# Attention with unscaled probabilities: the inverse sums go through a product with the identity and meet the value product's result

### What is the reference?

```python
MLA_HEADS = 8; QK_HEAD_DIM = 96; V_HEAD_DIM = 64; Q_BLOCK = 128
def attend(q, k, v):
    s = jnp.einsum('bqhd,bkhd->bhqk', q, k, preferred_element_type=jnp.float32) * ATTN_SCALE
    p = jax.nn.softmax(s, axis=-1).astype(v.dtype)
    return jnp.einsum('bhqk,bkhd->bqhd', p, v)
...
def token_mixer(...):
    ...
    att_l = blocked_attend(q_l, k_all, v_all).reshape(b, l, MLA_OUT)      # 256 latent queries, 512 keys
    conv_l = gb_l * short_conv(gc_l * xv_l, conv_w)
    out_l = jnp.concatenate([att_l, conv_l], axis=-1) @ w_out
    if not ctx_out:                                                       # the last layer
        return out_l, None
    att_c = attend(q_c, k_c, v_c).reshape(hc.shape[0], hc.shape[1], MLA_OUT)   # 256 context queries and keys
    ...
```

### Which lines change?

The exponentials are turned and multiplied with the values as they are. VectorE takes the reciprocals of a pair's two sums in one instruction. Behind each value product, two more products per pair, with a head's 128 inverse sums repeated over 64 columns as weights and the identity as the moving operand, put the inverses into the next 128 columns of the same bank, one copy for each of the head's 64 rows. VectorE copies them to SBUF, multiplies the value product by them into SBUF, and splits the result as before.

```diff
+        attended_parts = arena[:, 42, :].rearrange("p (r k q) -> p r k q", r=2, k=2)
...
-                        pe.wait_ge(sem("prob"), seen(i) + m + 1)
+                        pe.wait_ge(sem("exp"), seen(i) + m + 1)
...
+                        pe.wait_ge(sem("sums_inverted"), seen(i) // 2 + r + 1)
+                        for s in range(2):
+                            inverse = small[:, 16 + (m - 1 + s) % 4:17 + (m - 1 + s) % 4]
+                            last = nc.tensor.matmul(bank[r % 2][VD * s:VD * s + VD, P:2 * P], inverse.broadcast_to([P, VD]), ident,
+                                                    start=True, stop=True, skip_group_check=True)
                         last.then_inc(sem("attend_sum"), 1)
...
+                        if n >= 4:
+                            act.wait_ge(sem("sums_inverted"), seen(i) // 2 + (n - 4) // 2 + 1)
                         nc.scalar.activation(probs[:, n % 3, 0:keys], bank[SCORE_BANKS[n % 3]][:, 0:keys], ACT.Exp,
...
-                    if 0 <= m < len(units):
-                        keys = units[m][2]
+                    if 0 <= m < len(units) and m % 2:
                         dve.wait_ge(sem("exp"), seen(i) + m + 1)
-                        own.link(nc.vector.reciprocal(small[:, 16 + m % 4:17 + m % 4], small[:, 8 + m % 4:9 + m % 4]))
-                        nc.vector.tensor_scalar(probs[:, m % 3, 0:keys], probs[:, m % 3, 0:keys], small[:, 16 + m % 4:17 + m % 4],
-                                                None, ALU.mult).then_inc(sem("prob"), 1)
+                        if m >= 5:
+                            dve.wait_ge(sem("attend_sum"), seen(i) // 2 + (m - 5) // 2 + 1)
+                        nc.vector.reciprocal(small[:, 16 + (m - 1) % 4:18 + (m - 1) % 4], small[:, 8 + (m - 1) % 4:10 + (m - 1) % 4])\
+                            .then_inc(sem("sums_inverted"), 1)
...
                         dve.wait_ge(sem("attend_sum"), seen(i) // 2 + m // 2 + 1)
-                        out_ = bank[m // 2 % 2][:, 0:P]
+                        numerator, inverse = (bank[m // 2 % 2][:, k * P:(k + 1) * P] for k in range(2))
+                        spread_, out_ = (attended_parts[:, m // 2 % 2, k, :] for k in range(2))
+                        own.link(nc.vector.tensor_copy(spread_, inverse))
+                        own.link(nc.vector.tensor_tensor(out_, numerator, spread_, ALU.mult))
                         high = h_hi[:, hd // 2, tc * P:(tc + 1) * P]
                         own.link(nc.vector.tensor_copy(high, out_))
                         nc.vector.tensor_tensor(h_lo[:, hd // 2, tc * P:(tc + 1) * P], out_, high.bitcast(F32),
```

### What did one profiled run look like?

The page is one execution under the profiler, slowest core; times in us unless marked ns, Lnnn a source line. Parts: engine busy times, 40 slices in busy tenths (PEclk is TensorE's granted clock), DMA queues, the critical chain, the costliest instruction groups (busy, mean ns, idle before and its releaser), DMA issues.

```text
span 2238.4 us, 29045 instructions
## 1 busy us (share of the span) xinstructions
PE 2145.0 (96%) x11464; PEld 1806.3 (81%) x11464; DVE 1507.0 (67%) x2610; ACT 867.0 (39%) x1465; POOL 127.7 (6%) x106
## 2 busy tenths in 40 slices
PE   6999999998999999999999999899999998889998
PEld 4788888874688888888888888679998888778888
DVE  3777778757577775656576556767556677658984
ACT  4422222425452222234322235455455355533233
POOL 1000000015000000000000000410010000010001
PEclk8999999999999999999999999999998999999999
DMA  7455545330135555535455553326554232024444
GB/s 284 155 189 196 200 174 209 120 102 33 57 123 195 191 188 198 195 125 178 165 199 195 186 187 105 122 95 226 178 196 147 95 113 95 1 96 152 156 145 149
DMA packets 61415, 342.11 MB, mean 153 GB/s; under 512 B 6624, under 2 KB 8672, under 8 KB 31584
## 3 DMA queue, kind: packets, MB, share of 16 engines
q1 hardware_dynamic: 60096, 338.56, 43.1%
q10 hardware_dynamic: 1184, 1.70, 0.3%
HBM read 339.19 MB, written 1.05 MB: 152 GB/s over the span
## 4 chain that ended last, share of the span: by engine, by line
PE 88%; DVE 7%; ACT 2%; issue 1%; DMA 1%; SPq 0%; ACTq 0%; DVEq 0%
PE bank L582 46%; PE bank L590 23%; PE bank L1103 7%; PE bank L656 3%; DVE w_lo L1662 1%; PE bank L670 1%; PE bank L911 1%; PE bank L932 1%; ACT w_hi L1149 1%; DVE arena L2140 1%; DMA arena<-sides_in 1%; PE bank L611 1%; DVE arena L2230 1%; PE bank L893 1%; DVE small L2057 1%
## 5 line engine op out<-in xcount | busy, mean ns | idle before, releaser
L1662 DVE TENSOR_TENSOR w_lo<-raw,w_hi 128x1024 fp32r<-128x1024 f32 (+1 forms) x389 | 469.2, 1207 | 504.7 <-ACT w_hi L1149 503.1
L1149 ACT ACTIVATE w_hi<-raw 128x1024 fp32r<-128x1024 f32 (+1 forms) x389 | 403.4, 1037 | 1009.6 <-PE bank L582 1002.8
L582 PE MATMUL bank<-hidden_hi,w_hi 128*128 128x512 f32 (+1 forms) x1392 | 492.0, 363 | 2.5 <-ACT w_hi L1149 2.5
L582 PE MATMUL bank<-hidden_lo,w_hi 128*128 128x512 f32 (+1 forms) x1392 | 491.8, 363 | 0.0
L582 PE MATMUL bank<-h_hi,w_hi 128*128 128x512 f32 (+1 forms) x1416 | 462.2, 343 | 6.2 <-ACT w_hi L1149 4.8
L582 PE MATMUL bank<-h_lo,w_hi 128*128 128x512 f32 (+1 forms) x1416 | 459.8, 342 | 0.0
L1695 DVE CUSTOM_DVE_ANT_0 scratch<-columns_raw,late,params 128x1024 f32<-128x1024 f32 x288 | 360.1, 1279 | 4.6 <-issue 4.3
L590 PE MATMUL bank<-hidden_hi,w_lo 128*128 128x512 f32 (+1 forms) x1392 | 308.7, 363 | 2.0 <-DVE w_lo L1662 2.0
L582 PEld LDWEIGHTS bank<-h_hi,w_hi 128*128 128x128 f32 x1416 | 270.2, 191 | 38.2 <-ACT w_hi L1149 4.0
L582 PEld LDWEIGHTS bank<-hidden_hi,w_hi 128*128 128x128 f32 x1392 | 263.3, 189 | 43.4 <-issue 2.9
L582 PEld LDWEIGHTS bank<-hidden_lo,w_hi 128*128 128x128 f32 x1392 | 263.3, 189 | 40.5
(11 more groups left out here) (305 smaller groups left out, 2003.3 us busy)
## 6 DMA issues: line engine op xcount, KB each, us to landing
raw<-stream SPq DMA_DIRECT2D x221, 1024.0 KB, 5.0
columns_raw<-columns_in SPq DMA_DIRECT2D x176, 512.0 KB, 3.7
arena<-sides_in SPq DMA_DIRECT2D x6, 1024.0 KB, 16.8
x<-x_in SPq DMA_DIRECT2D x1, 2048.0 KB, 10.1
late<-cond_in SPq DMA_DIRECT2D x2, 1024.0 KB, 4.9
columns_raw<-sides_in SPq DMA_DIRECT2D x1, 1024.0 KB, 24.6
late<-sides_in SPq DMA_DIRECT2D x1, 1024.0 KB, 26.5
x<-ctx_in ACTq DMA_DIRECT2D x1, 1024.0 KB, 5.6
```

Of the source, the lines that this page charges most:

```text
L582: last = nc.tensor.matmul(acc, w_hi[:, buffer, kc, :], v(first_chunk + kc), start=start and kc == n == 0, stop=False)
L1149: nc.scalar.activation(w_hi[:, buffer, 0:chunks, :], raw[at % RING][:, 0:chunks, sub * P:(sub + 1) * P], ACT.Copy)\
L1662: nc.vector.tensor_tensor(w_lo[:, buffer, 0:chunks, :], raw[at % RING][:, 0:chunks, sub * P:(sub + 1) * P], w_hi[:, buffer, 0:chunks, :].b ...
```

### How fast was the old version?

| What | Value |
| --- | --- |
| Time, median of 3 runs | 2234.64 us (2232.99 to 2236.86) |
| Profiled execution: its time, its span | 2240.21 us, 2238.4 us |
| Busy share of PE, DVE, ACT, POOL | 96%, 67%, 39%, 6% |
| Chain that ended last: PE, DVE, ACT | 88%, 7%, 2% |
| Layer 0, 520 to 534 us: granted TensorE clock, busy PE, DVE, ACT | 0.63; 11.01, 9.35, 7.10 us |
| Layer 0, 534 to 583.8 us: the same | 1.00; 43.92, 38.48, 30.75 us |
| Layer 1, 1443 to 1483 us: the same | 0.96; 35.43, 26.63, 23.30 us |

### What was predicted before the run?

The bound was a loop over pairs of units through TensorE, VectorE and ScalarE. Layer 1's 3.5 us and layer 0's 7.5 to 10 summed to 11 to 13.5, less about 2: predicted 2244 us, range 2238 to 2250.

### What happened to the run time?

Change in run time: +0.27%.

| | Time, median of all runs | Ratio to the kernel before, 95% interval |
| --- | --- | --- |
| before | 2234.60 us | |
| after | 2241.43 us | 1.0027, 1.0018 to 1.0035 |

The change costs 6.8 us by the medians. The profiled execution of after took 2239.56 us (span 2237.7), that of before 2240.21 (span 2238.4). These two spans must not be subtracted: the one execution of before that was profiled ran with a mean granted TensorE clock of 0.981, at 0.63 from 520 to 534 us, where the one of after shows 1.00 (1.00 is 2.4 GHz, and 0.63 is a mean of stretches at 1.2 and at 2.4 GHz). What can be compared are stretches at a granted clock of 1.00 in both.

A forecast was written before the change was run, and what follows sets the result against it.

The forecast's parts named there:

- the scaling is mostly off the loop: Attention stages: two reciprocals and two scalings a pair are removed, mostly off the path; in layer 1 not in the loop.
- the case for a gain: Layer 0: earlier transposes let three engines interleave anew, winning over 0.5 us a pair; about 2229 us; chance of faster 0.09.
- the forecast's credit of 0.50 us a period: Layer 0: the scaling stands once in the chain of a four-pair period, at 0.50 us, and its removal is subtracted.
- its 0.23 us a pair: TensorE, behind each value product: two 64-column products, four records at 0.058 us, add 0.23 us.
- VectorE's four dependent operations delay the row maximum: VectorE, before the next row maximum: four dependent operations of 0.33 us, 1.3 in all, where it did two.
- layer 0 grows by 1.9 to 2.6 us per period: Layer 0, four-pair period: growth of about 1.9 to 2.6 us, 7.5 to 10 us for four periods.
- up to 0.85 us each: Layer 0, pairs whose next scores have 256 keys: cast and subtraction are in the chain; growth up to 0.85 us.
- 0.45 each, less 0.50 for the scaling: Layer 0, the other pairs: growth of 0.45 us each, less the scaling of 0.50 us.
- the 0.45 a pair of layer 1: Layer 1: the score product hides 1.09 us of VectorE's operations, 0.2 more appears; 0.45 us per pair, 3.5 for 8.
- about 2 for shorter operations out of SBUF and for the low clock in the first pairs: Whole kernel: about 2 us taken off the sum for SBUF operands and the first pairs, where the clock is low.

The follow-up runs named there:

- the four experiments: Against before, 2234.27 us: changed kernel with VectorE's four operations behind the next row maximum, 2237.48; spread products ahead of value product, 2236.38; both moves, 2231.94; removal alone, 2233.01 us.

### Why was the prediction right, and which terms were mis-sized?

Main cause. The change took 48 scalings and 24 of 48 reciprocals off VectorE where they were hidden, and put two additions into the one loop that sets the pace of the attention: value product, VectorE, row maximum, exponential, copy of the turned probabilities, next value product. The additions are a spread product of 0.24 us on TensorE behind each value product, and two more dependent operations on VectorE ahead of the next row maximum. A pair went from 4.24 to 4.52 us in layer 1, and four pairs from 13.91 to 15.82 us in layer 0. The number that shows the cause: with the spread product issued ahead of the value product, and VectorE's operations behind the next row maximum, the kernel does the same work and takes 2231.94 us instead of 2241.43; before took 2234.3 to 2234.6.

Point by point:

- That the scaling is mostly off the loop was right. With the additions left out, so that only the removal remains, the kernel took 2233.01 us, a gain of 1.3 us; the loop in layer 1 stayed at 4.23 us, and layer 0 gained 0.10 us of 13.91. So the case for a gain, by which the earlier transposes would win over 0.5 us a pair in layer 0, is not borne out. Neither is the forecast's credit of 0.50 us a period for the one scaling that stood in layer 0's chain: with it gone the chain runs there through the exponential and the copy, and the period fell by only 0.10.
- That the spread product, four records of 64 columns of weights, costs its 0.23 us a pair was right. It measured 0.24 in the chain of waits; issued ahead of the value product, it took 0.22 less in each pair, and the kernel 2236.38 us instead of 2241.43. The Trainium skill, "TensorEngine Tiling (Array Packing)", section "When to Use Tiling", gives a twofold column tiling for 64 columns of weights. The trace agrees: with 128 columns moving, a record of the 64-column products takes 0.054 us (1.09 less 0.66, over 8), where the score product's two records over 512 columns take 0.86, 0.108 for each 128 columns.
- That VectorE's four dependent operations delay the row maximum was right, but the 1.3 us for them (0.33 each) were too much. They took 1.20 us, since the cast out of SBUF is 0.23 and not 0.29, and the row maximum starts about 0.08 us ahead of the end of the last of them, so that its own 0.70 shows as 0.61. In layer 1 a pair therefore grew by 0.28 us and not by 0.45. The Trainium skill, "VectorE: DVE Perf Modes", section "The TRN2 errata — SBUF-src ops pay a fixed extra latency per instruction", gives a float32 tensor_tensor add of N elements (N + 151) / 0.96 ns; for 128 elements that is an estimate of 0.291 us. The trace agrees: 0.291 us for the multiplication out of PSUM, 0.293 for the subtraction. By that formula more than half of such an operation is a fixed part; no run here changed the size of one.
- That layer 0 grows by 1.9 to 2.6 us per period was right at its lower end, 1.91, but in part by luck, since two errors offset each other. The two pairs whose next scores have 256 keys were to grow by up to 0.85 us each and grew by 0.71 and 0.72. The other two were to grow by 0.45 each, less 0.50 for the scaling, 0.40 together; they grew by 0.19 and 0.29, which is 0.29 each, near the 0.28 of layer 1, less the 0.10 that the removal gave.
- The total was forecast too high, 2244 against 2241.43 us, within the range. Of these 2.6 us the 0.45 a pair of layer 1 explains 1.5 (3.5 us forecast, 7 intervals of 0.28 are 2.0). The forecast also left out the two ends of each stage, which nearly cancel. At the start the removed reciprocal and scaling do stand in the chain: 1.07 us before the first transposes of layer 0 (523.45 to 524.52) and 0.77 in layer 1. At the end, from the last value product to the output projection, it was 1.81 us before and is 2.62 after, in both layers.
- What stays open: at a clock of 1.00 in both kernels the terms give 7.2 us for 15 intervals of layer 0 (1.91 / 4 each), 2.0 for layer 1, 1.6 for the two ends and -1.8 for the two starts, 9.0 in all, where the medians differ by 6.8 and the interval of the ratio reaches from 4 to 7.8. Some 1 to 5 us come back elsewhere; the forecast had allowed about 2 for shorter operations out of SBUF and for the low clock in the first pairs.
- The traces show the difference at the starts of the stages, where the clocks differ. From the first row maximum to the third value product layer 0 took 15.49 us before, with a granted clock of 0.63 from 520 to 534 us, and 12.23 after, at 1.00; the terms alone would make it 0.1 us shorter. Layer 1, from its first row maximum to its first value product, took 7.21 us at 0.76 and 5.16 at 1.00. From first row maximum to output projection the two stages together therefore grew by only 4.25 us between the two profiled executions. The low clock at the start of layer 0 was seen again in the other kernel without spread products: with the additions left out it was 0.63 from 520 to 534 us, and that start took 14.56 us. The kernels with spread products were granted 0.88 to 1.00 there. Whether the added products hold the clock up, and so pay back part of what they cost, was not tried; each kernel has one profiled execution.

What pointed the right way was to ask, for every removed and every added instruction, whether it lies in the chain of one period, and not what share of its engine's busy time it is. By busy time the change looked good: VectorE's fell from 11.03 to 9.36 us in a period of four pairs of layer 0, while the period grew from 13.91 to 15.82.

### What carries over to other kernels?

When several engines with fixed programs hand one pipeline round, find the loop in the chain of waits, over one whole period, and cost a change by what it puts into that loop; work taken off an engine elsewhere gives little (here 1.3 us for 48 scalings and 24 reciprocals). Moving a normalisation behind the product makes it smaller, but also puts it between a product and whatever the same engine must do next, so its place in that engine's program has to move with it. Here the order alone was worth 9.5 us, more than the change itself cost.

### What did the runs show of the hardware that was not expected?

The same program is granted different clocks in different executions. Of the 35 runs of before that were timed with the four experiments, the 28 with a mean granted clock of 0.986 to 0.989 took 2232.27 to 2235.37 us, and the 7 with 0.981 to 0.984 took 2237.76 to 2240.40. That spread is as large as the effect studied; the profiled execution of before, at 0.981, took 2240.21.

In these traces a VectorE operation that does not need the result of the one ahead of it starts before that one's record ends: the row maximum at 549.78 us, the subtraction ahead of it at 549.57 with 0.29 us, an overlap of 0.08. The multiplication, which needs the copy ahead of it, starts 0.04 behind that one's record (548.66 with 0.29, then 548.99).
